# A two-layer diffusion backbone on one core: the modulation matmuls in unsplit fp32 and spread over other stages

## The chip, the cores and the metric

The kernel runs on one core of one Trainium2 chip. The metric is the time of one execution on the device in microseconds (us); lower is better. The core has five engines with a queue each: TensorE (PE) for matmuls, VectorE (DVE), ScalarE (ACT), GpSimd (POOL) and SyncE (SP), which here issues the transfers from memory. Engines meet through semaphores.

## The reference

A hybrid backbone of two layers over 512 latent tokens and 256 context tokens, model width 1024, all in float32. Both layers modulate their two norms and gate their two branches with vectors computed from one conditioning vector per stream:

```python
sc, scc = silu(c), silu(c_ctx)[None]
for i in range(2):
    mx = (sc @ w_mod[i] + b_mod[i]).reshape(B, 6, D)      # w_mod[i]: 1024 x 6144
    mc = (scc @ w_mod[i] + b_mod[i]).reshape(1, 6, D)
    shx1, scx1, gx1, shx2, scx2, gx2 = [mx[:, k, None, :] for k in range(6)]
    ...                                                   # the same six of mc
    xn = rms_norm(hx, norm_g[i, 0]) * (1 + scx1) + shx1
    cn = rms_norm(hc, norm_g[i, 0]) * (1 + scc1) + shc1
    ox, oc = mixer_i(xn, cn)                              # i = 0: latent attention and Fourier; 1: neighbourhood attention
    hx = hx + gx1 * ox
    xn2 = rms_norm(hx, norm_g[i, 1]) * (1 + scx2) + shx2
    ...                                                   # context in layer 0 alike
    y = swiglu(h_all) if i == 0 else moe(h_all)           # 2816 wide dense; 8 experts, top 2
    hx = hx + gx2 * y[...]
```

So the modulation of a layer is a product of a 2 x 1024 matrix with a 1024 x 6144 one, 25 MB of weights for each layer. Its first third (shift, scale, and the start of the gate) is wanted by the layer's first norm, the rest from its output projection on.

## The kernel before

Activations lie transposed, features on the 128 partitions and 768 tokens (`T`) along the free axis; `res` holds the residual as 8 chunks of features (`KC`).

Float32 accuracy comes from a split. ACT copies a weight unit of 128 x 1024 (`U`) from `raw` to `w_hi` in a shorter format (`hi_unit`, L537), DVE writes what is left over to `w_lo` (`lo_unit`, L542), and `mm3` (L384) multiplies hi by hi, hi by lo and lo by hi. Activations are split in the same way. Plain float32 matmuls, unsplit, serve the sums of squares of the norms (`norm_pe`, L551) and the transposes.

Weights come as *triples*, three units of 512 KB in one transfer, from a tensor `stream` in the order of use. SP issues all of them from one list in order and waits, ahead of each, for the semaphore that frees its buffer. `raw[0]`, `raw[1]`, `raw[2]` are the buffers, each for one triple.

The work goes in phases, each closed by `phase_end`, where all engines but SP drain and meet. In order: mods0, norm0, ain (input projection of layer 0, six blocks), lat (the norms of the latent vectors), four (Fourier), att0 (six pairs of heads), split0 and out0 (output projection), mlp (with norm 1 at its beginning; the SwiGLU, in two blocks of 384 tokens, 22 column chunks each, 22 rows of weights per block), mods1, norm1 (the first norm of layer 1, called norm 2 in the semaphores `nr`), att1 (eight pairs), split1, out1, and moe.

The modulation of a layer (`mods_pe`, `mods_act`, `mods_dve`) is a phase of its own, mods0 and mods1. Sixteen triples, 48 units; a unit holds two chunks of 128 features by 512 outputs, four units make one block of 512 outputs, and twelve blocks make the layer. Each unit is split like other weights. The conditioning vectors, split too, are the stationary operand `scond_hl`, 128 columns of which four are not zero, and the weights move, 512 columns at a time:

```python
for h in range(2):
    for w in (whi, wlo):
        ins = pe.matmul(bank(b, 0, 512), scond_hl[:, 2 * q + h, :],
                        w[r][:, h * 512:(h + 1) * 512], ...)
```

ACT copies a block's rows to `mrow`, and four small matmuls with `hl_sum` (L896) turn them and add hi and lo parts. At the end DVE adds the bias and forms `mods` and `nsc`, the columns that the norms and gates read.

A norm over 768 tokens goes so: ACT squares eight chunks, PE sums them over the partitions, ACT takes the root, DVE the reciprocal (`rstd`); then for each chunk DVE multiplies (`zb`), ACT scales and shifts by the modulation columns (`xfb`) and writes the hi part, DVE the lo part (L592). `linear` runs a projection by blocks `m`, each with eight chunk steps, into four pairs of PSUM banks in turn; `lin_evac` says that a pair is free.

The kernel begins with SP issuing fifteen constants, the activations `xT` last of them, on one queue with the weights, and every engine waits for all of them.

Of the kernel before, what the change touches and what calls it, by code (L numbers as in the profile page):

```python
# [45 lines left out]
BIG = 1e30  # L46
GROUP = 4
# [56 lines left out]
def plan():  # L104
    at, u, f = {}, [0, 0, 0], [0, 0, 0, 0]
    for name, nu, nf in (("md0", (N_MOD,) * 3, (4, 4, 4, 4)), ("ain", (2, 2, 2), (1, 1, 0, 0)),
# [4 lines left out]
                         ("md1", (N_MOD,) * 3, (4, 4, 4, 4)),  # L111
# [17 lines left out]
def _build(nc, io, ctx):  # L129
# [34 lines left out]
    scond = place("scond", [P, KC, 2], F32)  # L164

    scond_hl = place("scond_hl", [P, KC, P], F32R)
    hl_sum = place("hl_sum", [P, 2], F32)
# [29 lines left out]

    am = Area(x_start)
    raw_m = am("raw3", [P, 3, U])
    mrow = [am(f"mrow{i}", [P, 512]) for i in range(3)]  # L200
# [144 lines left out]
    m_blk = sem("m_blk")  # L345
# [3 lines left out]
    raw_full = [sem(f"raw_full{i}") for i in range(4)]  # L349
    hi_ready = [sem(f"hi_ready{i}") for i in range(3)]  # L350
# [16 lines left out]
    s_zero = sem("s_zero")  # L367
# [20 lines left out]
    def pieces(n):  # L388
# [3 lines left out]
        "mods0", "norm0", "ain", "lat", "four", "att0", "split0", "out0", "mlp", "mods1", "norm1",  # L392
# [27 lines left out]
    def all_of(t):  # L420
        return t[tuple(slice(None) for _ in t.shape)]

    CONSTS = (("ident", ident), ("ones", ones), ("cond", cond), ("bmod", bmod), ("ng", ng), ("gcol", gcol),
              ("ones96", ones96), ("ones64", ones64), ("onesr", onesr), ("half2", half2),
              ("hl_sum", hl_sum), ("eps", eps), ("qtab", qtab),
              ("ktab", ktab), ("xT", res))
# [4 lines left out]
    def _(sp):  # L431
        for name, tile in CONSTS:
            sp.dma_start(all_of(tile), io[name]).then_inc(s_const, 16)
# [14 lines left out]
        def load_mods(l):  # L448
            row0 = (TR_MOD0, TR_MOD1)[l]
            u = AT[("md0", "md1")[l]].u  # L450
            with sp.Fori(0, N_MOD // 4) as j:
                for s in range(4):

                    sp.wait_ge(lo_ready[2], j * 4 + (LO0 + u[2] + s - 3))
                    sp.sem_inc(s_fetch, 1)
                    load_dyn(j * 4 + (row0 + s), s, raw + [raw_m])
# [10 lines left out]
        load_mods(0)  # L467
        slots_split(AT["ain"].u)
        load_list("ain", [W[TR_AIN + n] for n in range(2)], 2)
# [3 lines left out]
        load_list("pr0", [W[TR_PAIR0 + n] for n in range(PAIRS0)], 2)  # L473
        slots_split(AT["out0"].u)
        load_list("out0", [W[TR_OUT0 + n] for n in range(3)], 3)

        slots_split(AT["mlp"].u)

        load_list("mlp", [W[TR_MLP + n] for n in range(FF_CHUNKS)] * 2, 2)
# [11 lines left out]
        slots_split(AT["md1"].u)  # L491
        sp.wait_ge(s_phase, 4 * (PHASES["mlp"] + 1))
        load_mods(1)
        slots_split(AT["pr1"].u)
        base = AT["pr1"].u
        for n in range(PAIRS1):
            if n >= 2:
                for r in range(3):
                    sp.wait_ge(lo_ready[r], LO0 + base[r] + n - 1)
            load(W[TR_PAIR1 + n], n % 2, raw_full)  # L500
            if n == 0:
                sp.wait_ge(s_phase, 4 * (PHASES["norm1"] + 1))
# [42 lines left out]

    def norm_pe(pe, nb, n, sq):
        SQ, SUM = nr[:2]
        for k in range(KC):
            pe.wait_ge(SQ, nb * 8 + (k + 1))
            for a, b in pieces(n):  # L550
                ins = pe.matmul(slot(3, a, b), ones[:, :], sq[k % 2][:, a:b], start=k == 0, stop=k == KC - 1)  # L551
# [3 lines left out]
    def norm_act(act, nb, src, n, sq, rs, z, xf, cols, dst_hi, weights=lambda: None):  # L555
# [7 lines left out]
        act.activation(rs[:, 0:n], slot(3, 0, n), ACT.Sqrt, bias=eps[:, 0:1], scale=1.0 / D).then_inc(STD, 1)  # L563
        for k in range(KC):
            act.wait_ge(Z, nb * 8 + (k + 1))
# [13 lines left out]
    def norm_dve(dve, nb, src, n, rs, z, xf, dst_hi, dst_lo, weights=lambda: None):  # L579
# [5 lines left out]
        for k in range(KC + 1):  # L585
            if k < KC:
# [71 lines left out]

    def pair_hi(act, l, i, s, fills, r):
        n = UNITS[l][r]  # L660
        hi_unit(act, r, raw[s][:, r, 0:n], n, s, fills + 1, i + AT[("pr0", "pr1")[l]].u[r])

    def pair_lo(dve, l, i, s, fills, r):
        n = UNITS[l][r]
        lo_unit(dve, r, raw[s][:, r, 0:n], n, i + (AT[("pr0", "pr1")[l]].u[r] + 1))
# [212 lines left out]
    def _(pe):  # L878
        pe.sem_inc(m_tr, 3)
# [8 lines left out]
        def mods_pe(l):  # L888

            u = AT[("md0", "md1")[l]].u  # L890

            def turn_block(j, b):

                pe.wait_ge(m_row, j * 3 + (12 * l + b + 1 + 3))
                for n in range(4):
                    ins = pe.matmul(PS[:, 7, ds(j * 24 + (b * 4 + n) * 2, 2)], mrow[b][:, n * P:(n + 1) * P],  # L896
                                    hl_sum[:, :], start=True, stop=True)
                ins.then_inc(m_tr, 1)

            def turn(j, first=False):  # L900
                for b in range(3):
                    pe.wait_ge(m_row, j * 3 + (12 * l + b + 1))
                    for q in range(4):
                        t, r = (b * 4 + q) // 3, (b * 4 + q) % 3
                        pe.wait_ge(lo_ready[r], j * 4 + (LO0 + u[r] + t + 1))
# [1293 lines left out]
```

## Time and profile before

| | us |
|---|---|
| median of 3 runs | 2686.26 |
| lowest, highest | 2682.81, 2690.34 |
| the profiled execution, its own time | 2691.81 |
| its span in the profile | 2690.0 |

The profiled execution took 1.8 us beyond its span, and was 5.5 us above the median. Times in rows are counted from the start of the span. Page 1 of the profile gives each engine's busy time and its share of the span; the tables of stretches give busy times of all engines between two moments, the granted clock of TensorE as a share of 2.4 GHz (PEclk), and what the transfers moved.

### The profile page before, as it was taken

Reading aid. Unit: us, or ns where it says so; the run is one execution under the profiler, and the core shown is the slowest. Engines: PE = TensorE matmul, PEld = TensorE weight load, DVE = VectorE, ACT = ScalarE, POOL = GpSimd, SP = SyncE. Lnnn points to the kernel's source line nnn. Section 1 sums busy time; section 2 is a strip of 40 time slices with the busy share of each in tenths; the row PEclk is TensorE's granted clock in tenths of the full one; section 3 lists DMA queues with packets and bytes.
Section 4 is the critical chain, followed back from the end, with each engine's and each line's share of the span. In section 5 each row is a group of like instructions: output and inputs, shape, how many; then the busy total and the mean of one; then the engine's idle time right before and its main releaser. Section 6 shows DMA issues by size and latency. Waiting matters only on the chain. (4 is left out here: it accounts for less than half of the span.)

```text
span 2690.0 us, 34582 instructions
## 1 busy us (share of the span) xinstructions
PE 2327.4 (87%) x12696; PEld 2048.6 (76%) x12697; DVE 1547.0 (58%) x2069; ACT 1332.6 (50%) x1914; POOL 282.6 (11%) x226
## 2 busy tenths in 40 slices
PE   5685888887899999999767888888787998998997
PEld 4474777777699999999646788788676787787886
DVE  5616555554344433443555544454537987898997
ACT  5624454444244423332464433443346776776776
POOL 0000333331000000000001322222100000000000
PEclk9887988888999999999887888888878998999999
DMA  8311000010123333333630110002019998998997
GB/s 353 133 48 71 24 24 23 0 71 1 71 95 118 141 119 120 138 118 118 268 130 38 59 54 37 37 37 85 1 43 359 360 351 308 351 349 327 362 354 258
DMA packets 43168, 400.21 MB, mean 149 GB/s; under 512 B 6512, under 2 KB 7408, under 8 KB 12912
## 3 DMA queue, kind: packets, MB, share of 16 engines
q1 hardware_dynamic: 39424, 385.21, 37.3%
q0 software_dynamic: 3600, 13.11, 2.0%
q8 instruction: 87, 1.43, 0.2%
q14 instruction: 57, 0.47, 0.1%
HBM read 387.81 MB, written 11.53 MB: 148 GB/s over the span
## 5 line engine op out<-in xcount | busy, mean ns | idle before, releaser
L542 DVE TENSOR_TENSOR w_lo<-raw,w_hi 128x1024 fp32r<-128x1024 f32 (+2 forms) x277 | 324.6, 1188 | 388.6 <-ACT w_hi L537 388.2
L537 ACT ACTIVATE w_hi<-raw 128x1024 fp32r<-128x1024 f32 (+2 forms) x298 | 297.7, 1015 | 393.0 <-PE ps L384 331.5
L1912 DVE TENSOR_TENSOR w_lo<-raw,w_hi 128x1024 fp32r<-128x1024 f32 x302 | 361.9, 1222 | 62.0 <-ACT w_hi L1520 53.8
L1520 ACT ACTIVATE w_hi<-raw 128x1024 fp32r<-128x1024 f32 x302 | 319.0, 1059 | 81.5 <-PE ps L384 66.1
L829 POOL TENSOR_TENSOR p<-p,rinv 128x768 f32<-128x768 f32 (+2 forms) x136 | 158.5, 1165 | 1309.6 <-DVE rinv L817 1309.6
L384 PE MATMUL ps<-xm_hi,w_hi 128*128 128x384 f32 x704 | 239.2, 340 | 10.7 <-DVE xm_lo L592 10.4
L384 PE MATMUL ps<-w_hi,xq_hi 128*128 128x512 f32 (+1 forms) x576 | 229.9, 399 | 15.4 <-issue 14.0
L384 PE MATMUL ps<-xm_lo,w_hi 128*128 128x384 f32 x704 | 235.7, 335 | 0.0
L384 PE MATMUL ps<-xm_hi,w_lo 128*128 128x384 f32 x704 | 235.7, 335 | 0.0
L384 PE MATMUL ps<-w_hi,xq_lo 128*128 128x512 f32 (+1 forms) x576 | 221.1, 384 | 0.0
L384 PE MATMUL ps<-w_lo,xq_hi 128*128 128x512 f32 (+1 forms) x576 | 221.1, 384 | 0.0
L384 PE MATMUL ps<-xn_hi,w_hi 128*128 128x512 f32 (+1 forms) x416 | 149.2, 359 | 58.0 <-DVEq L397 54.3
L384 PE MATMUL ps<-pt_hi,v_hi 128*128 128x128 f32 x624 | 174.5, 280 | 7.0 <-DVE pt_lo L783 7.0
L384 PE MATMUL ps<-pt_lo,v_hi 128*128 128x128 f32 x624 | 178.3, 286 | 0.0
L384 PE MATMUL ps<-pt_hi,v_lo 128*128 128x128 f32 x624 | 177.5, 284 | 0.0
L707 PE MATMUL ps<-ident,p 128*128 128x128 f32 x624 | 112.3, 316 | 70.8 <-POOL p L829 69.4
L739 ACT ACTIVATE mix<-ps 64x128 f32 (+1 forms) x136 | 37.0, 272 | 237.0 <-PE ps L384 236.9
L384 PE MATMUL ps<-xn_lo,w_hi 128*128 128x512 f32 (+1 forms) x416 | 146.2, 352 | 0.0
L384 PE MATMUL ps<-xn_hi,w_lo 128*128 128x512 f32 (+1 forms) x416 | 145.1, 349 | 0.0
L384 PEld LDWEIGHTS ps<-xm_hi,w_hi 128*128 128x128 f32 x704 | 132.6, 188 | 14.9 <-issue 10.1
L707 PEld LDWEIGHTS ps<-ident,p 128*128 128x128 f32 x624 | 78.1, 160 | 82.3 <-POOL p L829 82.3
L384 PEld LDWEIGHTS ps<-w_hi,xq_hi 128*128 128x128 f32 x576 | 113.0, 196 | 34.7 <-issue 16.7
(316 smaller groups left out, 5558.8 us busy)
## 6 DMA issues: line engine op xcount, KB each, us to landing
raw<-stream SPq DMA_DIRECT2D x199, 1536.0 KB, 8.4
raw_e<-stream SPq DMA_DIRECT2D x33, 1536.0 KB, 8.6
biasb<-bias SPq DMA_DIRECT2D x8, 896.0 KB, 4.5
res<-xT SPq DMA_DIRECT2D x1, 3072.0 KB, 10.7
raw<-fourier SPq DMA_DIRECT2D x2, 1536.0 KB, 8.3
rows<-xt SPq DMA_DIRECT2D x1, 2048.0 KB, 7.5
out<-res_t SPq DMA_DIRECT2D x1, 2048.0 KB, 17.9
rows<-zeros SPq DMA_DIRECT2D x1, 512.0 KB, 8.2
```

The lines of the kernel that those rows point to most:

```text
L384: ins = pe.matmul(out, w[a], x[b], start=first and n == 0, stop=last and n == 2, skip_group_check=skip)
L537: act.activation(whi[r][:, 0:cols], src, ACT.Copy).then_inc(hi_ready[r], 1)
L542: dve.tensor_tensor(wlo[r][:, 0:cols], src, whi[r][:, 0:cols].bitcast(F32), ALU.subtract).then_inc(lo_ready[r], 1)
L707: ins = pe.transpose(slot(j % 4, n * P, (n + 1) * P), p[j % 2][:, n * P:(n + 1) * P], ident[:, :])
L739: act.activation(mix[h * 64:(h + 1) * 64, ds(i, 1), b * P:(b + 1) * P], slot(j % 4, 768, 896)[h * 64:(h + 1) * 64, :], ACT.Copy).then_inc( ...
L829: pool.tensor_tensor(p[j % 2][:, 0:n], p[j % 2][:, 0:n], rinv[:, j % 8:j % 8 + 1].broadcast_to([P, n]), ALU.mult).then_inc(A["p"], 1)
L1520: act.activation(ring_hi[r][:, :], raw_e[s][:, u % 3, :], ACT.Copy).then_inc(ring_hi_ready[r], 1)
L1912: dve.tensor_tensor(ring_lo[r][:, :], raw_e[s][:, u % 3, :], ring_hi[r][:, :].bitcast(F32), ALU.subtract).then_inc(ring_lo_ready[r], 1)
```

## The change

- **The modulation matmuls are unsplit float32.** `scond` is 128 x 8 x 30, zero but for columns 14 and 15, so that a window of 8 or 16 columns over it puts the two result rows of each block of 512 outputs in rows of their own. `mod_unit` multiplies a unit in two float32 matmuls with that window stationary and the raw weights moving. There is no split on ACT and DVE for them. Blocks 0 to 3 (`MOD_HEAD`) gather in one PSUM bank, blocks 4 to 11 in another; each is copied once (`mod_rows`), turned by four transposes (`mod_turn`) and finished by three DVE steps (`mod_columns`).
- **They are placed by hand.** Of layer 0, six triples between the sums and the scaling of norm 0, two among the chunk steps of the first block of ain, one at the start of lat and seven at its end. Of layer 1, two between att0 and split0, three after the sums of norm 1, six inside the SwiGLU stream, one at each point of `MOD_MLP`, and five after the sums of the next norm. The phases mods0, norm0 and mods1 are gone.
- **Their loads are placed by hand too,** into `mod_x0` to `mod_x3`, `mod_e0`, `mod_e1` and free `raw` buffers, each behind a wait for the earlier use of buffer and semaphore (`mod_free`). The list of SP begins with `xT` and six triples; the thirteen other constants (without `hl_sum`) are issued from ACT.
- **The first three weight units of ain are split between chunks of norm 0**, and its first block takes each chunk as it arrives (`arrives`).
- Smaller: `linear` uses three pairs of banks, the norms' sums another pair; the weights of a pair of heads in layer 0 lie in one unit; output projection rows wait for the triples that hold their buffers; the square `sqr` moves from lat to the end of four; the semaphore `s_zero` goes.

```diff
+MOD_HEAD = 4
+MOD_FIRST = 6
+MOD_AIN = 2
+MOD_SPLIT, MOD_N1 = 2, 3
+MOD_MLP = {(0, 12): 5, (1, 2): 6, (1, 6): 7, (1, 10): 8, (1, 14): 9, (1, 18): 10}
+MOD_MLP_LOADS = {12: 6, 26: 7, 29: 8, 32: 9, 34: 10, 37: 11}
+MOD_NORM1 = 11
...
+    MODS = [[(X0, RF0, 1), (X1, RF1, 1), (X2, RF2, 1), (X3, RF3, 1), (E0, m_full_x, 1), (E1, m_full_e, 1),
+             (raw[2], RF2, 2), (E0, m_full_x, 2), (E1, m_full_e, 2), (raw[2], RF2, 3), (X2, m_full_x, 3), (X3, RF3, 2),
+             (E1, m_full_e, 3), (raw[2], RF2, 4), (X2, m_full_x, 4), (X3, RF3, 3)],
+            [(raw[1], m_full_x, 5), (raw[2], RF2, 5), (X2, m_full_x, 6), (X3, RF3, 4), (E1, m_full_e, 4)]
+            + [(E1, m_full_e, n) for n in range(5, 12)]
+            + [(raw[2], RF2, 7), (E0, m_full_x, 7), (E1, m_full_e, 12), (raw[2], RF2, 8)]]
...
     def _(sp):
-        for name, tile in CONSTS:
-            sp.dma_start(all_of(tile), io[name]).then_inc(s_const, 16)
+        sp.dma_start(all_of(res), io["xT"]).then_inc(s_x, 16)
...
+        for n in range(MOD_FIRST):
+            load_mod(0, n)
+        for n in range(2):
+            sp.wait_ge(m_used, n + 1)
+            load(W[TR_AIN + n], n, raw_full)
+        for n in range(MOD_FIRST, 10):
+            load_mod(0, n)
+        sp.wait_ge(used[2], USED0 + AT["ain"].u[2] + 2)
+        for n in range(10, N_MOD):
+            load_mod(0, n)
...
+            load(W[TR_MLP + n % FF_CHUNKS], n % 2, raw_full)
+            if n == 2:
+                load_mod(1, 5)
+            if n in MOD_MLP_LOADS:
+                load_mod(1, MOD_MLP_LOADS[n])
...
+        def mod_unit(l, t, n):
+
+            tile, full, fill = MODS[l][t]
+            if n == 0:
+                pe.wait_ge(full, 16 * fill)
+            b, q = divmod(3 * t + n, 4)
+            part, b0, rows = mod_part(b)
+            first = 14 - 2 * (b - b0)
+            for h in range(2):
+                k = 2 * q + h
+                ins = pe.matmul(PS[0:rows, MOD_BANKS[l][part], 0:512], scond[:, k, first:first + rows],
+                                tile[:, n, h * 512:(h + 1) * 512], start=b == b0 and k == 0,
+                                stop=b in (MOD_HEAD - 1, 11) and k == KC - 1)
+            if n == 2:
+                ins.then_inc(m_used, 1)
...
         pe.wait_ge(s_const, 16 * len(CONSTS))
-        pe.wait_ge(s_scond, 4)
-        mods_pe(0)
-        phase_end(pe, "mods0")
         norm_pe(pe, 0, T, sqb)
-        phase_end(pe, "norm0")
-        linear("ain", 6, xn, T, 0)
+        pe.wait_ge(s_scond, 2)
+        mods(0, range(MOD_FIRST))
+        mod_turn(0, 0)
+
+        def arrives(k):
+            if 1 <= k <= 3 * MOD_AIN:
+                mod_unit(0, MOD_FIRST + (k - 1) // 3, (k - 1) % 3)
+            pe.wait_ge(nr[7], k + 1)
+
+        linear("ain", 6, xn, T, 0, arrives)
         phase_end(pe, "ain")
 
+        mods(0, [MOD_FIRST + MOD_AIN])
...
+        mods(0, range(MOD_FIRST + MOD_AIN + 1, N_MOD))
+        mod_turn(0, 1)
         phase_end(pe, "lat")
...
         phase_end(pe, "att0")
+        mods(1, range(MOD_SPLIT))
         phase_end(pe, "split0")
...
         norm_pe(pe, n1, TB, mn_sq)
+        mods(1, range(MOD_SPLIT, MOD_SPLIT + MOD_N1))
         for t in range(2):
             block_pe(t)
         phase_end(pe, "mlp")
-        mods_pe(1)
-        phase_end(pe, "mods1")
         norm_pe(pe, NORM_AT["n2"], T, sqb)
+        mods(1, range(MOD_NORM1, N_MOD))
+        mod_turn(1, 1)
         phase_end(pe, "norm1")
```

## Rows read from the trace of the kernel before

**Rows 1.** The page: busy time and share of the span.

```profile
PE 2327.4 (87%) x12696; PEld 2048.6 (76%) x12697; DVE 1547.0 (58%) x2069; ACT 1332.6 (50%) x1914; POOL 282.6 (11%) x226
```

**Rows 2.** Table of stretches: length, busy by engine (PE, PEld, DVE, ACT, POOL), PEclk, DMA.

```profile
8.00:12.00 4.00, 0.00 (x0) 0.00 (x0) 0.00 (x0) 0.00 (x0) 0.00 (x0) 1.00 1.09 438
24.20:101.00 76.80, 66.10 (x288) 48.00 (x288) 56.55 (x52) 52.35 (x59) 0.00 (x0) 0.98 0.78 307
101.00:141.20 40.20, 12.12 (x32) 6.77 (x32) 23.16 (x20) 28.05 (x37) 0.00 (x0) 0.68 0.11 45
105.80:113.50 7.70, 7.70 (x26) 4.50 (x25) 0.07 (x1) 5.33 (x7) 0.00 (x0) 1.00 0.00 0
195.00:217.85 22.85, 5.80 (x12) 2.94 (x12) 19.55 (x13) 7.38 (x10) 0.00 (x0) 0.70 0.00 0
648.00:652.00 4.00, 2.47 (x7) 2.15 (x8) 3.50 (x3) 1.95 (x3) 0.00 (x0) 0.50 0.00 0
760.00:1297.00 537.00, 536.20 (x3077) 533.15 (x3075) 215.51 (x250) 181.73 (x242) 0.00 (x0) 1.00 0.32 119
1300.00:1384.00 84.00, 66.29 (x288) 48.12 (x288) 57.79 (x53) 55.04 (x61) 0.00 (x0) 0.90 0.79 316
1384.00:1424.00 40.00, 12.25 (x32) 6.72 (x32) 23.16 (x20) 27.71 (x37) 0.00 (x0) 0.68 0.01 3
```

**Rows 3.** Transfers: count, size of one, us from issue to landing (median).

```profile
raw<-stream SPq DMA_DIRECT2D x199, 1536.0 KB, 8.4
res<-xT SPq DMA_DIRECT2D x1, 3072.0 KB, 10.7
```

**Rows 4.** Timeline of ACT: start, length, line, tiles [idle before, releaser].

```profile
100.97 0.84 ACT L560 ACTIVATE sqb<-res 128x768 f32<-128x768 f32 x1 [2.82 <-DVEq L397]
...
110.24 0.84 ACT L560 ACTIVATE sqb<-res 128x768 f32<-128x768 f32 x1 [0.45 <-PE ps L551]
111.53 0.84 ACT L560 ACTIVATE sqb<-res 128x768 f32<-128x768 f32 x1 [0.45 <-PE ps L551]
...
152.21 1.06 ACT L537 ACTIVATE w_hi<-raw 128x1024 fp32r<-128x1024 f32 x1 [12.07 <-PE ps L384]
...
160.59 1.06 ACT L537 ACTIVATE w_hi<-raw 128x1024 fp32r<-128x1024 f32 x1 [6.62 <-PE ps L384]
...
195.05 0.84 ACT L1325 ACTIVATE l_sq<-plat 128x768 f32<-128x768 f32 x1
...
217.85 0.84 ACT L1339 ACTIVATE four_in_hi<-plat 128x768 fp32r<-128x768 f32 x1 [1.79 <-DVEq L397]
...
1383.63 0.84 ACT L560 ACTIVATE sqb<-res 128x768 f32<-128x768 f32 x1 [2.83 <-DVEq L397]
```

**Rows 5.** Timeline of DVE, end of norm 0 and end of the SwiGLU.

```profile
138.10 0.96 DVE L592 TENSOR_TENSOR xn_lo<-xfb,xn_hi 128x768 fp32r<-128x768 f32 x1 [0.25 <-ACT xn_hi L577]
140.17 0.96 DVE L592 TENSOR_TENSOR xn_lo<-xfb,xn_hi 128x768 fp32r<-128x768 f32 x1 [1.12 <-ACT xn_hi L577]
...
1297.02 0.74 DVE L1752 SCALAR_TENSOR_TENSOR res<-ps,mods,res 128x128 f32<-128x128 f32 x2 [9.46 <-PE ps L384]
```

**Rows 6.** Timelines of DVE and PE, split0 and norm 1.

```profile
639.90 1.83 DVE L1693 TENSOR_TENSOR mix0s_lo<-mix,mix0s_hi 128x768 fp32r<-128x768 f32 x2 [2.31 <-ACT mix0s_hi L1386]
...
649.53 0.77 PE L384 MATMUL ps<-mix0s_hi,w_hi 128*128 128x512 f32 x1 [11.00 <-DVE w_lo L542]
...
721.22 6.11 PE L551 MATMUL ps<-mn_sq,ones 128*128 128x384 f32 x16 [1.93 <-ACT mn_sq L560]
736.32 0.66 PE L384 MATMUL ps<-xm_hi,w_hi 128*128 128x384 f32 x1 [8.98 <-DVE xm_lo L592]
...
743.85 0.56 DVE L592 TENSOR_TENSOR xm_lo<-sg,xm_hi 128x384 fp32r<-128x384 f32 x1 [0.60 <-ACT xm_hi L577]
```

**Rows 7.** Waits of SP's queue: us in total, times, longest.

```profile
SPq L464 <- DVE w_lo L542: 729.1, 46, 66.0
```

More of the change, by code:

```diff
@@ L446, in load_dyn, with mod_free, load_mod, load_pair0 @@
                          ).then_inc(raw_full[s], 16)
[L448 to L456, printed above, removed]
+        def mod_free(l, n):
+            earlier = [m for m in range(l * N_MOD + n) if MODS[m // N_MOD][m % N_MOD][1] is MODS[l][n][1]
+                       or MODS[m // N_MOD][m % N_MOD][0] is MODS[l][n][0]]
+            if earlier:
+                sp.wait_ge(m_used, earlier[-1] + 1)
+        def load_mod(l, n):
+            tile, full, _ = MODS[l][n]
+            mod_free(l, n)
+            sp.dma_start(tile[:, :, :], three(W[(TR_MOD0, TR_MOD1)[l] + n])).then_inc(full, 16)
+        def load_pair0(n):
+            sp.dma_start(raw[0][:, n % 2, :], three(W[TR_PAIR0 + n])[:, 0, :]).then_inc(raw_full[n % 2], 16)
         def load_list(name, rows, slots):
@@ L501, in _ @@
             if n == 0:
+                sp.wait_ge(s_phase, 4 * (PHASES["mlp"] + 1))
+                for t in range(MOD_NORM1 + 1, N_MOD):
+                    load_mod(1, t)
                 sp.wait_ge(s_phase, 4 * (PHASES["norm1"] + 1))
@@ L585, in norm_dve @@
         for k in range(KC + 1):
+            between(k)
             if k < KC:
@@ L886, in _ @@
             pe.sem_inc(a_sem[l]["o"], NPT[l])
[L888 to L905, printed above, removed]
-                        for h in range(2):
-                            for w in (whi, wlo):
-                                ins = pe.matmul(bank(b, 0, 512), scond_hl[:, 2 * q + h, :],
-                                                w[r][:, h * 512:(h + 1) * 512], start=q == 0 and h == 0 and w is whi,
-                                                stop=q == 3 and h == 1 and w is wlo)
-                        ins.then_inc(used[r], 1)
-                    pe.drain().then_inc(m_blk, 1)
-                    if b or not first:
-                        turn_block(j, b - 1)
-            turn(0, True)
-            with pe.Fori(1, N_MOD // 4) as j:
-                turn(j)
-            turn_block(N_MOD // 4, -1)
@@ new lines, in mods, with mod_turn @@
+        def mods(l, ts):
+            for t in ts:
+                for n in range(3):
+                    mod_unit(l, t, n)
+        def mod_turn(l, part):
+            rows = (2 * MOD_HEAD, 24 - 2 * MOD_HEAD)[part]
+            pe.wait_ge(m_row, 2 * l + part + 1)
+            for n in range(4):
+                ins = pe.transpose(bank(MOD_BANKS[l][part], n * rows, rows), mrow[0:rows, n * P:(n + 1) * P],
+                                   ident[0:rows, 0:rows])
+            ins.then_inc(m_tr, 1)
@@ L1965, in _ @@
     def _(pool):
-        for name in ("mods0", "norm0", "ain", "lat", "four"):
+        for name in ("ain", "lat", "four"):
             phase_end(pool, name)
```

228 lines of the change are left out of this document (121 added, 107 removed).

## The prediction

> **What bounds the kernel now.** I read the page's busy shares first: PE is busy 87% of the span [rows 1], so work put on PE is dear unless PE stands idle where it is put. Then the table of stretches [rows 2], which is what the argument rests on. The reader is to see three kinds of stretch in it. Two stretches do nothing but modulation: 24.2 to 101 and 1300 to 1384, each with 16 triples of weights loaded, split by ACT and DVE and multiplied, with nothing else beside them. In the norms (101 to 141.2 and 1384 to 1424) and in the latent stage (195 to 217.85) PE is busy 12.12 and 12.25 of 40 us and 5.80 of 22.85 us: room. In the SwiGLU stream (760 to 1297) PE is busy 536.20 of 537.00 us: no room, so what is put there is paid in full.
>
> **The price of an unsplit triple.** In norm 0 PE runs unsplit fp32 matmuls back to back from 105.8 to 113.5 at a granted clock of 1.00 [rows 2]; ACT's squares, which wait for them, start 1.29 us apart [rows 4], and 768 moving columns pass in that time: 1.68 ns a column. A unit of weights has 1024 columns, so 1.72 us; a triple has three, 5.16 us of PE; 32 triples 165 us. All of them are still loaded, 1536 KB each [rows 3]. The stationary side will have 8 or 16 columns where those rows have 128. No row shows that form; dearer than 5.16 I exclude at full clock, and as the lower bound I take half, 2.58 (the split form streams such a piece twice, the unsplit one four times the single pass). I take 5.16, since the moving columns set the pace in every row here. At half clock it would be 10.3; that is a rival.
>
> **Start.** Before, the first square comes at 100.97 [rows 4]. After, xT is the first transfer. It took 10.7 us from its issue [rows 3], with small constants still ahead of it, so it lands at about 11.5; the thirteen constants now go out from ACT and share the engines, some 1.2 MB at 438 GB/s [rows 2], up to 2.8 us. I take 12.5 (11.5 to 14.3). From first square to last sum it was 13.1 us (100.97 to about 114.1: the last two squares, one pace more [rows 4]), so the sums end at 25.6. The six leading triples arrive by then or during the work: at 438 GB/s one takes 3.6 us, and PE takes 5.16. PE: 31.0 us, to 56.6. Then the hand-over (an ACT copy, four small transposes, three small DVE steps; no row has it whole, I take 2.4 us of 1.5 to 4): to 59.0, with rstd and the first normalised chunk long ready.
>
> The norm's chunks went 2.07 us apart on DVE [rows 5]. Now the split of three weight units lies among them, 1.06 us on ACT each [rows 4], so the last chunk is ready near 59.0 + 8 x 2.1 + 3 x 1.06 + 1 = 80. PE waits for the first split weights, about 64.0, and then has eight chunk steps of 1.05 us (a block of eight is 8.4 us, 152.21 to 160.59 [rows 4]) and six units of 1.72: 18.7 us, to 82.7, or 85 if it begins at half clock. I take 83 where before it was 152.2. The five blocks behind it are unchanged, 42 us, and the latent stage begins at 125.9 instead of 195.05: **-69.2 us**. That the first block runs beside the norm is part of this; PE cannot overtake the chunks.
>
> **Latent stage.** It was 22.8 us long (195.05 to 217.85 [rows 4]), set by DVE. Now PE has one triple first (5.16), the three sums (2304 columns, 3.9 us), and seven triples (36.1), then the hand-over, 1.9: 47.0 us. PE sets its end, DVE's chain finishes under it. **+24.2 us.** Its later triples are requested once the first block area is free, at 125; two land by 134, the rest as buffers are released each 5.16 us, 8.4 us after issue [rows 3], in time. In the Fourier stage one ACT square (0.83 us, moved behind the last evacuation, which the others wait for) is added, and DVE's modulation steps lie under PE. A warmer PE at its start gives about as much back: 0 (-2 to +1).
>
> **Layer 1's share.** Between attention and the output projection DVE splits from 639.90 on and PE waits until 649.53, then starts at clock 0.50 [rows 2, 6]. Two triples fill 10.3 us there; the phase ends some 3 us later, and PE starts warm, which returns about 2.5 (an estimate: the 4 us shown at 0.50 and one more, halved): +1. The output projection's rows two and three now wait for these triples; row two is wanted 25 us later, so that is hidden. Norm 1: sums end at 727.3, PE idles until 736.32 and is fed chunk by chunk until 743.85 [rows 6]. Three triples last to 742.8; the first block then runs unhindered, 3.9 us, instead of ending at 745: +1.5. In the SwiGLU stream six triples on a full PE: **+31.0**. The second modulation stretch goes: DVE's last step ends at 1297.76 and the next norm's first square comes at 1383.63 [rows 4, 5], with 0.3 us of phase change kept: **-85.6**. Norm 2: sums (13), five triples (25.8), hand-over (2.5), 41.3 against 40.4; but PE no longer starts the first pair at half clock, the same 2.5 or so: -1.5.
>
> At nothing: the projections' turn over three bank pairs instead of four (an evacuation of 0.8 us has two blocks of 8.4 us to finish in; lost cover would cost 0.8 a block); the pair weights packed in one row (smaller transfers, far ahead of use); the s_zero wait (two projections of PE lie above it).
>
> **Sum.** -69.2 + 24.2 + 0 + 1 + 1.5 + 31.0 - 85.6 - 1.5 = **-98.6 us**. The profiled execution took 2691.8 us, so its like will take 2593.2; it was 5.5 above the median of 2686.3, which gives **2588 us**. Said the other way: 162 us of stretches go, 31 us come back in the stream, 24 in the latent stage and 31 ahead of norm 0's use, which an 88 us earlier start of norm 0 pays for.
>
> **Rivals.**
> - *The constants come late.* They leave on ACT's queue while xT and six triples are queued on SP's. If the engines served by time of issue, the last constants would wait behind 12.6 MB: at 438 GB/s 29 us and some latency, norm 0 starting at 34 rather than 12.5: +21.5, 2610. For it: the squares wait for all constants. Against: no more than that, since the trace has one queue of this kind. The Trainium skill, "DMA: Bandwidth & Descriptors", section "Queues, rings and completion order", says that each engine goes round robin between the queue rows that have work; by it the constants take their share at once and the start stays near 12.5. No run here has shown that yet. Chance 0.08.
> - *The stream stalls.* SP serves one list in order. Six loads for layer 1 stand in the SwiGLU stream, five of them into one buffer that PE must have released; a weight row queued behind one that waits comes late. SP already waits there for splits, 729.1 us in 46 waits [rows 7], each row going out as soon as its slot is free. Its 44 rows pass in 561 us (736.32 to 1297.02 [rows 5, 6]), 12.8 us each; less 8.4 to land that leaves 4.4. Half a landing lost five times is 21 us: 2609. Against: each such load stands a block or so behind PE's use. Chance 0.08.
> - *The narrow stationary side is cheap.* At 2.58 a triple, the 19 exposed ones (six ahead, two in the first block, five or so in the latent stage, six in the stream) give back 49 us: 2540. Chance 0.04.
> - *The clock.* Unsplit matmuls at the lower of the two levels: a triple takes 10.3 us and 32 of them add 165 us, little of it hidden: 2588 + 165 = 2753, slower than before. It decides from where a triple costs 3.1 us more (98.6 / 32), so from 8.2 us. For it: PE is at 0.50 when it begins after a wait (648 to 652). Against: 1.00 from 105.8 to 113.5 in just this kind of work [rows 2]. Chance 0.02.
> - *Nothing gained*, several stages each growing by what went: 0.01.
>
> **The numbers.** The forecast has 0.77; its own range is 2573 to 2603 (start -1 to +2, first block -1 to +2, latent stage with later loads 0 to +5, Fourier -2 to +1, the two half-clock credits 0 to +5, and the median's own spread of 4). To hold eight in ten and the two rivals near 2610 it goes to 2571 to 2613. A difference within 0.3%, 8 us, is what a measurement of this kernel cannot tell from none. Faster by more: all but the clock and nothing gained, 0.97; within: 0.01; slower: 0.02.
>
> **What would show it.** First square near 12.5 and none at 34; six triples of 5.2 us each, then the first block ending near 83; no stretch of PE without other stages' work from there on; latent stage 47 us long with PE its last engine; SwiGLU 31 us longer with PE still without gaps; first square of norm 2 within a microsecond or two of the stream's end. Wrong if the triples run at a clock near 0.5, if PE waits for DMA in any of them, or if ACT waits for constants past 15 us.

## The result, and the profile after

The changed kernel takes **2614.22 us** (median of 4 runs, 2612.24 to 2615.20) against 2687.64 us for the kernel before (4 runs, 2682.81 to 2690.34): ratio 0.9728, 95% interval 0.9711 to 0.9745. It is faster by 73.4 us. I had forecast 2588 and a range of 2571 to 2613; the sign and most of the gain are as forecast, but the time lies 1.2 us above the range, and 26 above the forecast.

The profiled execution of the changed kernel took 2614.22 us (span 2612.3), so between the two profiled executions the difference is 77.6 us where the sum said 98.6. That gap of 21.0 us is what has to be found. The other 5 us of the miss come from scaling: the profiled execution of before stood above its median (5.5 us, which the forecast took off again), and that of after stands on it.

The page, busy times and one of the queues (packets, MB, share of 16 engines). PE answers to [rows 1]: its share rises from 87 to 90% while ACT and DVE lose 109 and 114 us.

```profile
PE 2353.2 (90%) x12520; PEld 1979.7 (76%) x12521; DVE 1433.0 (55%) x1974; ACT 1224.0 (47%) x1797; POOL 286.0 (11%) x226
...
q10 hardware_dynamic: 1872, 1.20, 0.1%
```

Queue q10 is new: it is ACT's, with the constants. Next the table of stretches, columns as in [rows 2].

```profile
4.00:36.00 32.00, 0.00 (x0) 0.00 (x0) 0.00 (x0) 1.28 (x1) 0.00 (x0) 1.00 1.00 407
49.00:81.00 32.00, 31.91 (x76) 6.73 (x74) 5.91 (x2) 1.47 (x3) 0.00 (x0) 1.00 0.54 195
81.00:87.20 6.20, 0.41 (x4) 0.33 (x5) 3.75 (x7) 4.93 (x8) 0.00 (x0) 0.85 0.71 264
87.20:92.00 4.80, 4.78 (x10) 2.13 (x10) 4.80 (x6) 4.77 (x7) 0.00 (x0) 0.50 0.00 0
152.50:200.00 47.50, 45.96 (x112) 11.68 (x112) 19.55 (x13) 7.92 (x11) 0.00 (x0) 1.00 0.67 265
712.00:1302.00 590.00, 589.19 (x3226) 550.44 (x3225) 231.44 (x274) 199.62 (x270) 0.00 (x0) 1.00 0.35 131
```

The first row is the surprise: for 32 us nothing computes, and the transfers run at 407 GB/s. The third and fourth are a hole of PE with a slow start behind it. The others are as full as they were meant to be. ACT's timeline, which answers to [rows 4], gives the places:

```profile
36.67 0.22 ACT L1361 ACTIVATE scond<-cond 128x16 f32<-128x16 f32 x1 [13.57 <-DMA ktab<-ktab]
36.79 1.56 ACT L615 ACTIVATE sqb<-res 128x768 f32<-128x768 f32 x2
...
49.95 0.90 ACT L618 ACTIVATE rstd<-ps,eps 128x768 f32<-128x768 f32 x1 [0.44 <-PE ps L604]
80.95 0.59 ACT L1368 ACTIVATE mrow<-ps 8x512 f32<-8x512 f32 x1 [30.09 <-PE ps L965]
...
110.44 1.06 ACT L587 ACTIVATE w_hi<-raw 128x1024 fp32r<-128x1024 f32 x1 [7.97 <-PE ps L402]
...
153.29 1.58 ACT L1388 ACTIVATE l_sq<-plat 128x768 f32<-128x768 f32 x2
...
199.99 1.57 ACT L1402 ACTIVATE four_in_hi<-plat 128x768 fp32r<-128x768 f32 x2 [0.56 <-PEq L415]
...
700.83 0.94 ACT L615 ACTIVATE mn_sq<-res 128x384 f32<-128x384 f32 x2 [25.30 <-DVEq L415]
...
727.57 0.49 ACT L1475 ACTIVATE sg<-ps 128x384 f32<-128x384 f32 x1 [2.19 <-PE ps L402]
...
1313.48 1.58 ACT L615 ACTIVATE sqb<-res 128x768 f32<-128x768 f32 x2 [12.19 <-DVEq L415]
```

The SwiGLU's last sum, from DVE's timeline of the changed kernel:

```profile
1312.66 0.74 DVE L1811 SCALAR_TENSOR_TENSOR res<-ps,mods,res 128x128 f32<-128x128 f32 x2 [9.45 <-PE ps L402]
```

Two places of the kernel before that [rows 4] lacks, from the same timeline of ACT:

```profile
720.55 0.94 ACT L560 ACTIVATE mn_sq<-res 128x384 f32<-128x384 f32 x2 [25.30 <-DVEq L397]
...
745.30 0.49 ACT L1411 ACTIVATE sg<-ps 128x384 f32<-128x384 f32 x1 [0.18 <-PE ps L384]
```

Taken pairwise, the two timelines split the difference of the spans (2690.0 to 2612.3) without a rest:

| stretch | before | after | change | forecast |
|---|---|---|---|---|
| to norm 0's first square | 100.97 | 36.79 | -64.2 | -88.5 |
| from there to the end of the first block | 51.24 | 73.65 | +22.4 | +19.3 |
| five blocks | 42.84 | 42.85 | 0 | 0 |
| latent stage | 22.80 | 46.70 | +23.9 | +24.2 |
| Fourier, attention, split, output projection | 502.70 | 500.84 | -1.9 | +1 |
| norm 1, to the first sigmoid (`sg`) | 24.75 | 26.74 | +2.0 | +1.5 |
| SwiGLU to its last sum, 1297.76 and 1313.40 | 552.46 | 585.83 | +33.4 | +31.0 |
| from there to norm 2's first square | 85.87 | 0.08 | -85.8 | -85.6 |
| to the last norm (`rn_sq`, 1973.07 and 1898.72) | 589.44 | 585.24 | -4.2 | -1.5 |
| to the end | 716.9 | 713.6 | -3.3 | 0 |

The first row alone is 24.3 us short. The DMA issues between 0 and 60 us name the culprit (queue, KB, median us from issue to landing):

```profile
res<-xT SPq DMA_DIRECT2D x1, 3072.0 KB, 10.1
...
ktab<-ktab ACTq DMA_DIRECT2D x1, 384.0 KB, 18.3
...
cond<-cond ACTq DMA_DIRECT2D x1, 8.0 KB, 10.5
eps<-eps ACTq DMA_DIRECT2D x1, 1.5 KB, 17.2
...
gcol<-gcol ACTq DMA_DIRECT2D x1, 4.0 KB, 29.5
```

And ACT's own queue in the timeline (start, length of the issue) adds when each left:

```profile
0.91 0.39 ACTq L1358 DMA_DIRECT2D cond<-cond  x1
...
1.81 0.45 ACTq L1358 DMA_DIRECT2D eps<-eps  x1
...
5.93 5.83 ACTq L1358 DMA_DIRECT2D onesr<-onesr  x1
...
18.38 3.35 ACTq L1358 DMA_DIRECT2D ktab<-ktab  x1
```

Issue plus landing time: `cond` is there at 11.4 us, half a microsecond behind xT, `eps` at 19.0 although it is 1.5 KB, `gcol` (4 KB) at 33.9, `ktab` at 36.7. From `cond` to `gcol`, the seventh, the constants land some 3.8 us apart whatever their size, which is about the time of one triple. The last triple is there at 34.0 as well, and the six constants that are left follow within 2.8 us.

Between `ones` and `eps`, from 14.70 to 18.50 us, the two queues moved (packets, MB, share of the engines; q1 is SP's queue, q10 ACT's):

```profile
q1 hardware_dynamic: 144, 1.57, 97.3%
q10 hardware_dynamic: 145, 0.00, 2.3%
```

That is one triple and one constant of 1.5 KB, in as many packets. All these loads have 144 packets: ACT's thirteen constants have 1872 in all, xT and the six triples 1008. The two queues are even within a single microsecond too: 35 packets each from 15 to 16 and from 16 to 17, 47 each from 17 to 18. So they advance packet for packet, and a small load lasts as long as the large one beside it.

From the tenth constant on ACT's issues also take 3.3 to 5.8 us instead of 0.4 to 0.8.

### The profile page after: what moved, and what is told of

It reads as the page before. It is cut to its first block and busy times, and to the rows that moved or that the text cites. A ratio compares the mean times of both kernels' runs of the same rounds, so it can differ in the third digit from the quotient of the medians.

```text
span 2612.3 us, 33468 instructions
## 1 busy us (share of the span) xinstructions
PE 2353.2 (90%) x12520; PEld 1979.7 (76%) x12521; DVE 1433.0 (55%) x1974; ACT 1224.0 (47%) x1797; POOL 286.0 (11%) x226
## 3 DMA queue, kind: packets, MB, share of 16 engines
q10 hardware_dynamic: 1872, 1.20, 0.1%
## 5 line engine op out<-in xcount | busy, mean ns | idle before, releaser
L592 DVE TENSOR_TENSOR w_lo<-raw,w_hi 128x1024 fp32r<-128x1024 f32 (+1 forms) x181 | 211.0, 1171 | 363.6 <-ACT w_hi L587 363.6
L587 ACT ACTIVATE w_hi<-raw 128x1024 fp32r<-128x1024 f32 (+2 forms) x202 | 200.5, 998 | 340.1 <-PE ps L402 324.5
L402 PE MATMUL ps<-k_hi,q_hi 128*128 128x512 f32 (+2 forms) x248 | 103.5, 417 | 34.1 <-issue 31.7
```

Of the source, the lines that this page charges most:

```text
L402: ins = pe.matmul(out, w[a], x[b], start=first and n == 0, stop=last and n == 2, skip_group_check=skip)
L587: act.activation(whi[r][:, 0:cols], src, ACT.Copy).then_inc(hi_ready[r], 1)
L592: dve.tensor_tensor(wlo[r][:, 0:cols], src, whi[r][:, 0:cols].bitcast(F32), ALU.subtract).then_inc(lo_ready[r], 1)
```

## The experiments

Eleven kernels ran, one of them twice, in four groups; each group had its own runs of the kernel before, whose medians went from 2690.1 to 2693.1 us where the result above has 2687.6. Differences are against the changed kernel, which ran only with the result, so between groups a few microseconds are told by the places in the traces and not by the times. Places are named as in the table above. **"Start"** is norm 0's first square.

**1. The triples wait for the constants.** SP gets one wait more, and the six triples leave when the constants are there.

```diff
         sp.dma_start(all_of(res), io["xT"]).then_inc(s_x, 16)
...
+        sp.wait_ge(s_const, 16 * len(CONSTS))
         for n in range(MOD_FIRST):
             load_mod(0, n)
```

> The six leading triples are requested only when all thirteen constants have landed; xT is still first. Theory (the two queues take turns transfer by transfer, so that each constant waits for one triple, 3.8 us): without triples beside them the constants land behind xT in some 3 us, ACT issues each in about 0.45 us without the stalls of 3.3 to 5.8 us, the first square starts at 14 to 16 instead of 36.8, PE never waits for a triple, and the time falls by 21 to 23 us, to about 2592. Rival (ACT's issuing or the small pieces themselves are slow): first square still at 30 or later, and the later triples make it no faster or slower, 2614 or more.

Measured 2593.46 us (2589.00 to 2598.37), ratio to before 0.9648 (0.9628 to 0.9668), 21 us under the changed kernel. From ACT's timeline:

```profile
10.75 0.46 ACTq L1359 DMA_DIRECT2D ktab<-ktab  x1
...
14.80 1.56 ACT L616 ACTIVATE sqb<-res 128x768 f32<-128x768 f32 x2
...
178.90 1.57 ACT L1403 ACTIVATE four_in_hi<-plat 128x768 fp32r<-128x768 f32 x2 [0.56 <-PEq L415]
```

`ktab` now lands 3.9 us after its issue instead of 18.3. The start is 22.0 us earlier and 21.1 of them are still there at the Fourier stage. So the late start is the constants' sharing with the triples: 22.0 of the 24.3 us that the table's first row is short.

**2. Only three constants on ACT's queue.** `cond`, `ones` and `eps` stay there; the other ten go to SP's queue behind the triples, and their readers wait for them.

```diff
-    CONSTS = (("cond", cond), ("ones", ones), ("eps", eps), ("bmod", bmod), ("ng", ng), ...
+    CONSTS = (("cond", cond), ("ones", ones), ("eps", eps))
+    LATE = (("bmod", bmod), ("ng", ng), ...
...
+        for name, tile in LATE:
+            sp.dma_start(all_of(tile), io[name]).then_inc(s_out, 16)
```

> Only cond, ones and eps go out from ACT; the other ten are issued by SP behind the six triples and waited for after the triples' matmuls. Theory (turns by transfer): cond lands at about 11, ones at 15, eps (1.5 KB) at 19, one triple apart, and the first square starts at about 19 instead of 36.8; time 17 or 18 us less than the changed kernel. Rival one (shares by bytes): three transfers of 74 KB in all are there with xT, first square near 12. Rival two (all of SP's transfers first): first square at 34.

One run, 2598.12 us: the start is at 19.20, as turns would have it. ACT's timeline:

```profile
1.82 0.45 ACTq L1362 DMA_DIRECT2D eps<-eps  x1
...
19.08 0.22 ACT L1365 ACTIVATE scond<-cond 128x16 f32<-128x16 f32 x1 [15.35 <-DMA eps<-eps]
```

The third constant still needs three turns: it leaves at 1.82 and lands at 19.0, as in the changed kernel. Bytes can't explain 17 us for 1.5 KB, and ACT's slow issues can't either, since here it issues only three. What is left is that each constant waits for one more transfer of the other queue. But SP issues a triple each 0.55 us and ACT a constant each 0.5, so turns between the queues and service in order of issue over both would look alike here. Two more kernels separate them; both start from this one and differ only in when ACT issues its three constants: when DVE has zeroed `scond`, or when the first triple has landed.

The wait for the zeroed `scond`, which the other kernel has as `act.wait_ge(RF0, 16)`:

```diff
+        act.wait_ge(s_scond, 1)
         for name, tile in CONSTS:
             act.dma_start(all_of(tile), io[name]).then_inc(s_const, 16)
```

> The kernel with three constants on ScalarE's queue, but ScalarE issues them only when VectorE has zeroed scond, at about 2.4 us instead of 0.9: so cond leaves after three or four of the triples instead of after xT alone. Why a small transfer lands late has two explanations that all runs so far fit. Turns between the queues: each constant waits for one more transfer of the other queue, whenever it left, so cond still lands with xT or one triple later, eps at 19.0 to 22.9, and the first square comes at 19.2 to 23. Service in order of issue over both queues: cond waits for xT and all triples issued before 2.4 us, three of them (22.9), ones for four (26.7) and eps for five (30.6), and the first square comes near 30.8.

> The same, but ScalarE issues the three constants only when the first triple has landed, at about 15 us, with all six triples long issued. Turns: cond lands with the second or third triple, 19 to 23, ones and eps 3.8 us apart behind it, and the first square comes at 26.5 to 30.5. Service in order of issue: all three wait for the sixth triple and land together near 34, the first square at 34.2, and more where ten late constants were issued before them.

One run each, 2594.96 and 2609.08 us. ACT's timeline and issues, first of the former, then of the latter:

```profile
2.40 0.39 ACTq L1363 DMA_DIRECT2D cond<-cond  x1
...
20.38 0.22 ACT L1366 ACTIVATE scond<-cond 128x16 f32<-128x16 f32 x1 [15.04 <-DMA eps<-eps]
```
```profile
14.53 0.39 ACTq L1363 DMA_DIRECT2D cond<-cond  x1
...
15.43 0.46 ACTq L1363 DMA_DIRECT2D eps<-eps  x1
...
30.73 0.22 ACT L1366 ACTIVATE scond<-cond 128x16 f32<-128x16 f32 x1 [13.47 <-DMA eps<-eps]
...
cond<-cond ACTq DMA_DIRECT2D x1, 8.0 KB, 8.5
eps<-eps ACTq DMA_DIRECT2D x1, 1.5 KB, 15.3
```

With 1.5 us more delay the three land at 12.7, 16.6 and 20.4, 1.3 to 1.4 later than before (11.4, 15.3, 19.0), where service in order of issue would have given 30.6. Issued behind all six triples they land at 23.0, 26.9 and 30.7, 3.8 us apart and ahead of the last triple, not together behind it; the first square, at 30.85, is 0.35 past the range expected from turns. So it is turns between the queues. The landings alone can't tell a turn of one packet from a turn of one transfer, since all these loads have 144 packets; that the queues are even within each microsecond speaks for the packet. A load with fewer packets was not tried.

**3. xT in eight transfers.** The triples and constants stay as changed; xT is cut by chunks, so that a turn against it is an eighth as long.

```diff
-        sp.dma_start(all_of(res), io["xT"]).then_inc(s_x, 16)
+        for k in range(KC):
+            sp.dma_start(res[:, k, :], io["xT"][:, k, :]).then_inc(s_x, 16)
```

> xT goes in eight transfers of 384 KB instead of one of 3 MB, nothing else changes. Theory (turns by transfer): eight constants get a turn during xT, five are left for the triples at 3.8 us each, so the first square starts at 28 to 32 instead of 36.8. Rivals (by bytes, or by time of issue): 36.8 as before, since the bytes and their order are the same.

One run, 2617.29 us; this expectation missed. From the DMA issues and ACT's timeline:

```profile
cond<-cond ACTq DMA_DIRECT2D x1, 8.0 KB, 3.7
...
gcol<-gcol ACTq DMA_DIRECT2D x1, 4.0 KB, 8.0
...
ktab<-ktab ACTq DMA_DIRECT2D x1, 384.0 KB, 29.1
```
```profile
36.31 0.22 ACT L1362 ACTIVATE scond<-cond 128x16 f32<-128x16 f32 x1 [27.28 <-DMA ktab<-ktab]
```

Seven constants now land between 4.6 and 11.9 us, beside the eight pieces of xT, about one per piece. The other six still meet the six triples, and the last of them lands with the last triple, at 36.3. ACT has issued all of them by 7.7 us here, without the slow issues, and it makes no difference. The two queues advance transfer against transfer, whether the large ones have 384 KB or 1536 (144 packets each, too). The expectation of 28 to 32 had eight constants beside the eight pieces and five turns left; seven got in, and six were left for six triples.

**4. A triple in the hole.** PE does one of the first block's two triples at once behind the hand-over instead of between chunk steps.

```diff
         mod_turn(0, 0)
+        mods(0, [MOD_FIRST])
...
-            if 1 <= k <= 3 * MOD_AIN:
-                mod_unit(0, MOD_FIRST + (k - 1) // 3, (k - 1) % 3)
+            if 1 <= k <= 3 * (MOD_AIN - 1):
+                mod_unit(0, MOD_FIRST + 1 + (k - 1) // 3, (k - 1) % 3)
```

> The seventh triple is multiplied right behind the hand-over, in the 5.2 us in which PE waits for the first split weights, instead of among the chunk steps of the first block. Theory (the first block ended 3 us late because PE went idle, began at half clock and had two triples to do besides): PE stays at full clock, the first block is then paced by the norm's chunks and ends near 105 instead of 110.4, time 4 to 6 us less, about 2609. Rival (the chunks already set the end of the block): no change, 2614.

Measured 2611.44 us (2606.59 to 2614.55) and, run again, 2612.17 (2608.90 to 2612.55). PE's timeline of the changed kernel, then of this one:

```profile
81.59 0.41 PE L981 MATMUL ps<-ident,mrow 8*128 8x8 f32 x4 [0.68 <-ACT mrow L1368]
87.22 0.76 PE L402 MATMUL ps<-xn_hi,w_hi 128*128 128x512 f32 x1 [5.22 <-DVE w_lo L592]
```
```profile
82.00 0.41 PE L981 MATMUL ps<-ident,mrow 8*128 8x8 f32 x4 [0.68 <-ACT mrow L1369]
82.34 5.32 PE L965 MATMUL ps<-raw,scond 128*16 128x512 f32 x12
87.64 0.47 PE L402 MATMUL ps<-xn_hi,w_hi 128*128 128x512 f32 x1
```

The wait of 5.22 us is filled and the first unit of weights behind it takes 0.47 us instead of 0.76: PE no longer starts at clock 0.50 [stretch 87.2 to 92 above]. The five blocks' start comes 5.1 us earlier, and so does the Fourier stage's first square (194.9 against 199.99). The whole kernel gained only 2 to 3 us where 4 to 6 were expected, and its interval overlaps the changed kernel's. The same kernel ran twice to see why:

> The kernel with a triple in the gap once more, word for word. Its first profile lost between the Fourier stage's first square and the end of attention 4 us against the changed kernel (423.9 and 420.0 us), and 1.6 in the split behind it, with nothing changed there, which hid the 5.1 us that the gap had given. If this belongs to the execution and not to the kernel, the second profile may show another length (420 to 424) for the same instructions, and the first block's end is again at 105.4. Rival: the kernel brings it about, by when attention begins; then attention takes 423.9 again.

From the Fourier stage's first square to the split behind attention, the same instructions in all kernels, it took 420.0 us in the changed kernel, 423.9 in the first profile of this one and 423.0 in the second. So the loss in attention comes back; 1.6 us lost in the split behind it in the first profile do not. Over all fourteen profiles, the kernel before included, the stretch took 419.5 to 424.0 us. It does not follow when the stretch begins: experiment 3 reaches it at 200.1, 0.1 us later than the changed kernel, and took 424.0. Experiment 7, which up to there is the changed kernel itself, took 420.0 again. In the changed kernel the granted clock was 0.89 there and PE busy 343 of 420 us (200 to 620). Why it varies stays open; a gain ahead of it can lose, or seem to gain, up to 4.5 us there.

**5. Both together.** Experiments 1 and 4 in one kernel.

> The wait ahead of the triples and the triple in the gap, together. If the late start (first square of norm 0 at 14.8 us instead of 36.8) and the hole after the first block's squares are two separate losses, both gains stand: first square near 14.8, first block's end near 83 us after start-to-mrow shifts of 22 and 5, four blocks' first square near 174 instead of 199.99, and the time near 2588 us. Rival: once norm 0 starts 22 us earlier, the inserted triple's data is not there yet when TensorE reaches the hole, or the hole has another cause; then it gives nothing more than the wait alone did, 2593 us, with the triple's load named as what ends the wait.

Measured 2587.66 us (2586.96 to 2589.07), ratio 0.9620 (0.9607 to 0.9634). Start 14.72, first block's end 84.99 (the changed kernel 110.44, so -25.5), Fourier 175.44 (-24.6). Both gains stand beside each other. The end was expected near 83; the sums took 14.6 us from first square to `rstd` instead of 13.2. The rows show where: PE took some 2.6 us for each of the first two chunks, and in the changed kernel for one only, at a granted clock of 1.00 in both. Why isn't explained.

**6. Five of six matmuls of a triple left out, in the latent stage.** The kernel computes something else: of each of the seven late triples of layer 0 only one matmul is left. Loads, copies and waits stay.

```diff
             for h in range(2):
                 k = 2 * q + h
+                if l == 0 and t >= 9 and (n, h) != (2, 1):
+                    continue
```

> Leaves out five of the six matmuls of each of the seven triples that stand in the stretch of lat (layer 0), so its output is not the reference's; loads, copies and waits stay. That is 7 x 4.3 = 30 us of TensorE's work. If that stretch is bound by TensorE and without the triples by the chain over VectorE and ScalarE as before the change (22.8 us, against 46.7), it gets some 22 us shorter, not 30, and the time is near 2592 us. Rival: the stretch's length comes from the loads of the triples or from the copies out of PSUM, and then it hardly changes: above 2608 us.

The stage shrinks from 46.70 to 27.36 us (153.23 to 180.59), -19.3 of the 30 taken out. PE's work is no longer what bounds it. DVE's chain is done at 177.8, and PE gets the last triple only then:

```profile
176.85 0.95 DVE L1695 TENSOR_TENSOR ckv_lo<-l_x,ckv_hi 128x768 fp32r<-128x768 f32 x1
```
```profile
177.34 1.89 PE L967 MATMUL ps<-mod_x,scond 128*16 128x512 f32 x2 [1.80 <-DMA mod_x<-stream]
```

So the loads of the triples set the end, 2.8 us after DVE's chain is done. That chain, which set the 22.8 us of before, is itself held up by the triple in front of the sums (5.2 us). The expectation, 22 us less and DVE's chain as the bound, missed by that. The kernel's own time, 2669.2 us, tells nothing: other modulation sends the tokens to other experts, and the last phase gathers 14 tiles instead of 13.

```profile
xraw<-rows,rows_i POOLq DMA_INDIRECT x14, 10.9
```

**7. The same in the SwiGLU stream,** for five of layer 1's triples (`l == 1 and 6 <= t <= 10`), the output again another one.

> Leaves out five of the six matmuls of each of five triples that stand in the SwiGLU stream (layer 1's), so its output is not the reference's; loads, copies and waits stay. That is 5 x 4.3 = 21.5 us of TensorE's work. If TensorE bounds the stream throughout, all of it comes back: the stretch from the first sigmoid to its end is 585.8 - 21.5 = 564.3 us and the time near 2593 us. Rival: the stream has slack which the triples partly fill, or its pace is set by the weights' loads; then less than 15 us come back, above 2599 us.

From the first sigmoid to norm 2's first square it takes 564.5 us (727.42 to 1291.91) instead of 585.9: -21.4 for 21.5 of PE's work taken out. The stream is paid in full. The kernel's time is 2542.56 us, with 12 tiles of tokens where the changed kernel has 13, so it is no measure either. The expectation of 2593 did not think of that.

**8. One queue, in order of need.** Experiment 5, with ACT issuing nothing: SP sends `cond`, `ones`, `eps`, xT, six triples, ten late constants.

```diff
+        for name, tile in CONSTS:
+            sp.dma_start(all_of(tile), io[name]).then_inc(s_const, 16)
         sp.dma_start(all_of(res), io["xT"]).then_inc(s_x, 16)
...
-        for name, tile in CONSTS:
-            act.dma_start(all_of(tile), io[name]).then_inc(s_const, 16)
```

> All loads at the start in one hardware queue and in order of need: cond, ones and eps, then x, then the six triples, then the ten constants that nobody needs before the first block; ScalarE issues none. The gap is filled as well. If the late start is a matter of two queues that take turns, x and the three constants land by about 12.4 us, the first square comes there, and the time is about 2.4 us below that of the kernel with the wait and the filled gap: near 2586 us. Rival: the ten late constants, queued behind 14 MB, land after about 45 us and are late for their first reader, or SyncE's own issue of them stalls and holds the next triples; then the time is above 2590 us with a wait on those constants in the chain.

Measured 2585.92 us (2581.19 to 2591.67), ratio 0.9616 (0.9602 to 0.9630). The time can't be told from experiment 5's, but the places can: start 12.42, first `plat` 82.58 (3.4 earlier), Fourier 171.17 (4.3 earlier).

```profile
12.42 1.57 ACT L620 ACTIVATE sqb<-res 128x768 f32<-128x768 f32 x2 [8.45 <-DMA res<-xT]
```

This is the start that the prediction had given the changed kernel (12.5), and here it is. The late constants, sent behind 12.6 MB, kept nobody waiting; SP was held up to 9.6 us in one of their issues and PE had work throughout.

**9. xT in four pieces on that one queue,** each with a semaphore of its own, so that ACT can square chunks as they come.

```diff
-        sp.dma_start(all_of(res), io["xT"]).then_inc(s_x, 16)
+        for i, done in enumerate((s_const, m_row, m_tr, s_x)):
+            sp.dma_start(res[:, 2 * i:2 * i + 2, :], io["xT"][:, 2 * i:2 * i + 2, :]).then_inc(done, 16)
```

> The one-queue kernel with xT sent as four transfers of two chunks each, so that the squares of norm 0 need not wait for all of it. At the pace seen (3 MB in 10.2 us from issue to landing, most of it at 430 GB/s) the first piece lands near 6 us and the last near 12.8. If the start is now a matter of when x is there, the first square comes near 6 instead of 12.42, and the root of the sums near 20 instead of 26.5, since TensorE sums two chunks in 2.4 us each at half clock and one in 1.29 later; the first triple is there by 16.1, so TensorE goes on with them at once, mrow is copied near 51 instead of 57.5, and the time is some 6.5 us below the 2585.9 of the one-queue kernel: 2579. Rival: the pieces keep TensorE waiting between chunks and its clock at the lower level until the last is there; then the root comes at 24 or later and under 3 us are gained.

Measured **2581.73 us** (2579.29 to 2586.23), ratio 0.9591 (0.9567 to 0.9615): by its median the best version here, 32 us under the changed kernel, though not to be told from experiment 8 by time alone. Start 6.98, `rstd` at 21.25 instead of 26.50, and the Fourier stage 5.2 us earlier. PE's timeline shows no idle time between its first matmul and the hand-over:

```profile
7.95 13.26 PE L610 MATMUL ps<-sqb,ones 128*128 128x512 f32 x32 [7.95 <-ACT sqb L623]
21.14 20.77 PE L973 MATMUL ps<-mod_x,scond 128*8 128x512 f32 x48
```

The first piece landed at 6.9 instead of 6, and the root came 14.3 us after the first square where 14 were expected, so 5.2 of the 6.5 us came; attention then took 1.7 longer and the split 1.6, and 2.1 of them were left at norm 2.

## Why the prediction missed, by its steps

- **Price of a triple: right.** 5.16 us from 1.68 ns a column; measured 30.95 us for the six leading ones (49.85 to 80.8) against 31.0. The narrow stationary side changes nothing, 8 columns or 16, so neither the rival at half that price nor the one of the clock came (granted clock 1.00 from 49 to 81).
- **Start: wrong, and this is the step that failed,** by 24.3 us of a gap of 21.0 (the other terms together gave 3.3 back). I let the constants "share the engines" by bytes, up to 2.8 us, and took 12.5. They shared by turns: seven constants went one by one beside xT and the six triples, until 34.0, the other six behind them, and all engines waited for the last, `ktab`, until 36.7. It is the sign that the prediction named, ACT waiting for constants past 15 us. Experiments 1 to 3 show it, above all the two late issues of 2, and 8 shows 12.42 once no second queue is there.
- **The rule I weighed.** The Trainium skill, "DMA: Bandwidth & Descriptors", section "Queues, rings and completion order", says that an engine takes turns between queue rows, draining a packet from one before it switches. The trace agrees: 144 and 145 packets of the two queues from 14.70 to 18.50, and `eps` 17.2 us from issue to landing, one 3.8 us turn for each place behind `cond`. What was wrong was my inference that by it the constants come at once. The turns are fair in packets and not in bytes, and a constant has as many packets here as a triple; so each lasts a whole turn as long as the other queue has work.
- **The rival "the constants come late"** gave 34 us for the start and 2610 for the time, at 0.08; 36.79 and 2614 came. Its mechanism was another, service by time of issue, which happens to give nearly the same in the changed kernel; the two late issues of experiment 2 exclude it. I ought to have asked what the rule does to the last constant, for which all engines wait, and not to the first.
- **Sums of norm 0: right,** 13.1 us (36.79 to 49.85).
- **First block: mis-sized by 3.1.** The wait of PE ahead of the first split weights was in the sum (from 59.0 to "about 64.0") and came: from the last leading triple to those weights it was 6.4 us (80.8 to 87.22) for 7.4. What follows took 23.2 us for 19.0. About 2.4 of that is the half clock that PE begins at for 4.8 us; I had it as "85 if" and took the value without it. The rest is the alternation: a chunk step and a unit take 3.08 us together (92.59 to 95.66) and not 1.05 + 1.72, some 0.3 more in each of six. Experiment 4 gets 5.1 us back, as a triple fills the wait and the slow start goes with it.
- **Latent stage: right,** 46.7 us for 47.0, with PE its last engine. In experiment 6, with most of those matmuls gone, the stage ends 19.3 us earlier, by then bound by the triples' loads; that DVE's chain finishes under PE is right (177.9 of 199.99).
- **Layer 1 outside the stream: right to about a microsecond each;** norm 1 +2.0 for +1.5. Norm 2 took 39.3 us to the first matmul behind it (1313.48 to 1352.82) where before it was 40.4 and 41.3 were forecast; PE starts there at full speed, where it had been at half. The other 3.1 of the -4.2 lie in that warm start, priced at 2.5, and in attention, and were not taken apart.
- **The stream: right in kind, mis-sized by 2.4.** PE stays full (589.19 of 590) and no load is late, so the rival of a stall fell; experiment 7 gets back all that it takes out. Six triples cost 33.4 and not 31.0: about 0.3 us more each time the dense stream is broken (at the first, PE's dense matmuls go on 5.44 us later and not 5.16), the rest unassigned.
- **The second modulation phase: right,** -85.8 for -85.6.
- **Fourier to output projection, and the last phase: shorter by luck.** They were 2.9 and 3.3 us shorter than forecast. Of the 2.9, 2.0 lie in Fourier and attention, which the sum had at 0 (-2 to +1) and which ranged over 4.5 us among the kernels; the last phase, which the sum left out, begins with indirect transfers, and its difference was not looked into. Without these 5.3 us the gap would have been 26.

## What to carry to other kernels

Moving small loads to a second queue to get them out of the way puts them in a line of turns: as long as the other queue has large loads, each small one lasts as long as one of them, if it has as many packets. Count the turns up to the last load that is waited for, not the bytes; or send everything in one queue in the order of need, which here gave 28 us together with one filled hole. And a forecast that names a slow start of PE should charge it.

## What the runs showed of the hardware

- Beside six loads of 1.5 MB on one queue, small loads on another land one for each of them, 3.8 us apart, at 407 GB/s in all; each load, of 1.5 KB or 3 MB, has 144 packets, and the queues move equally many, within a microsecond too. With xT cut into pieces of 384 KB the same loads land about 1.2 us apart.
- An issue of ACT or SP takes 0.4 to 0.8 us, and 3.2 to 5.8 (once 9.6) in the changed kernel and experiment 8 when about ten are under way on its queue. In experiment 3 thirteen go out on ACT's queue without that, so a count of one queue's transfers alone doesn't explain it.
- Unsplit float32 matmuls of 512 moving columns take 860 ns each (30.95 us for 36 of them; the profile shows two records for each) at full clock with 8 or 16 stationary columns, the 1.68 ns a column that [rows 4] show with 128.
